# The eighth chunk of the expert gate-up product as three f32r products instead of one f32 product

**Profiler page.** How to read it: one execution, slowest core, us unless ns; L and a number is a source line. 1 busy time by engine, 2 the same in 40 slices (tenths; PEclk the granted TensorE clock), 3 DMA queues, 4 the chain that set the end, 5 groups by cost and what they waited for, 6 DMA issues and landing times.

```text
span 1257.1 us, 17300 instructions
## 1 busy us (share of the span) xinstructions
PE 1180.8 (94%) x5690; PEld 827.7 (66%) x5690; DVE 879.0 (70%) x1288; ACT 685.8 (55%) x1065; POOL 290.4 (23%) x281
## 2 busy tenths in 40 slices
PE   6899898999999999999999999999999999999098
PEld 3786676777774487456666666666666666666076
DVE  3524763345553534878898999899899989986885
ACT  4422332444442112156878887887888788786321
POOL 1012494000000004224223223222322322231010
PEclk9999898999998999999999999999999999999599
DMA  8402122310003025747999999999999999996781
GB/s 310 167 1 67 34 80 88 147 56 1 1 1 134 0 93 226 299 163 298 383 384 384 388 381 385 389 388 383 386 385 377 372 380 385 385 372 225 311 325 51
DMA packets 57101, 301.17 MB, mean 240 GB/s; under 512 B 10309, under 2 KB 22361, under 8 KB 38490
## 3 DMA queue, kind: packets, MB, share of 16 engines
q1 hardware_dynamic: 40802, 263.77, 55.0%
q0 software_dynamic: 14336, 33.58, 7.6%
q10 hardware_dynamic: 1912, 3.15, 0.7%
HBM read 285.78 MB, written 31.46 MB: 252 GB/s over the span
## 4 chain that ended last, share of the span: by engine, by line
PE 86%; DVE 6%; POOL 3%; ACT 2%; issue 2%; DMA 1%; SPq 0%; ACTq 0%; DVEq 0%; POOLq 0%
PE bank L1837 14%; PE bank L1810 9%; PE bank L1811 8%; PE bank L1812 8%; PE bank L1543 5%; PE bank L1697 5%; PE bank L1814 4%; PE bank L1919 4%; PE bank L1668 4%; PE bank L1721 3%; PE bank L1794 3%; PE bank L1746 2%; PE bank L1638 2%; PE bank L1643 2%; PE bank L1655 2%
## 5 line engine op out<-in xcount | busy, mean ns | idle before, releaser
L1350 DVE TENSOR_TENSOR gu_lo<-arena,gu_hi 128x2048 fp32r<-128x2048 f32 (+1 forms) x128 | 258.7, 2021 | 53.5 <-ACT gu_hi L890 53.4
L890 ACT ACTIVATE gu_hi<-arena 128x1024 fp32r<-128x1024 f32 (+1 forms) x192 | 226.5, 1203 | 26.1 <-PE bank L1746 14.1
L665 POOL DMA_INDIRECT y_rows<-arena,idx x64 | 112.3, 1755 | 417.5 <-ACT arena L921 410.3
L1810 PE MATMUL bank<-gu_hi,xT_hi 128*96 128x512 f32 x448 | 180.8, 404 | 0.0
L1811 PE MATMUL bank<-gu_lo,xT_hi 128*96 128x512 f32 x448 | 178.1, 398 | 0.0
L1812 PE MATMUL bank<-gu_hi,xT_lo 128*96 128x512 f32 x448 | 177.4, 396 | 0.0
L1356 DVE TENSOR_TENSOR w_lo<-arena,w_hi 128x2048 fp32r<-128x2048 f32 x64 | 146.4, 2287 | 2.8 <-ACT w_hi L897 2.8
L897 ACT ACTIVATE w_hi<-arena 128x2048 fp32r<-128x2048 f32 x64 | 122.2, 1909 | 0.0
L545 POOL TENSOR_SCALAR rtmp<-ssum 128x1 f32<-128x1 f32 x20 | 7.2, 359 | 401.6 <-ACT arena L864 281.9
L1812 PEld LDWEIGHTS bank<-gu_hi,xT_lo 128*96 128x96 f32 x448 | 72.9, 163 | 31.4 <-issue 0.5
L1810 PEld LDWEIGHTS bank<-gu_hi,xT_hi 128*96 128x96 f32 x448 | 73.1, 163 | 27.8 <-issue 0.3
(11 more groups left out here) (305 smaller groups left out, 2180.8 us busy)
## 6 DMA issues: line engine op xcount, KB each, us to landing
arena<-in_w_exp_gu SPq DMA_DIRECT2D x64, 2048.0 KB, 8.3
arena<-in_w_exp_down SPq DMA_DIRECT2D x64, 1024.0 KB, 8.8
arena<-y_rows SPq DMA_DIRECT2D x16, 1024.0 KB, 7.9
arena<-in_w_in SPq DMA_DIRECT2D x8, 1024.0 KB, 5.3
arena<-in_w_in SPq DMA_DIRECT2D x6, 960.0 KB, 20.8
arena<-in_x SPq DMA_DIRECT2D x8, 512.0 KB, 6.3
arena<-in_w_out SPq DMA_DIRECT2D x1, 4096.0 KB, 13.0
arena<-in_w_ple_gate SPq DMA_DIRECT2D x1, 4096.0 KB, 15.8
```

The source lines that it names most:

```text
L665: pool.indirect_dma_start(y_rows, bass.IndirectOffsetOnAxis(idx[:, i.s8, 1:2], 0), y_sb[0:SLOTS, i.s2], None, bounds_check=last_y, oob_is_ ...
L890: act.activation(gu_hi[h][:, k0 - base:k1 - base], w_gu[i.s4][:, k0:k1], ACT.Copy).then_inc(a_guhi, 1)
L1350: dve.tensor_tensor(gu_lo[i.s4][piece], w_gu[i.s4][:, k0:k1], gu_hi[piece].bitcast(f32), ALU.subtract).then_inc(v_gulo, 1)
L1810: mm(out_gu, xT_hi[:, k], upper, start=k == 0, stop=False)
```

**Starting point.**

- median of 3 runs: 1260.47 us (1256.66 to 1260.83)
- profiled execution: 1259.04 us, span 1257.1 us
- PE busy: 1180.8 us (94%)
- DVE busy: 879.0 us (70%)
- ACT busy: 685.8 us (55%)
- PE in the chain that ended last: 86%
- DMA: 301.17 MB, 240 GB/s mean

**Reference program.**

```python
gu = jnp.einsum('td,edf->tef', xt, w_exp_gu)      # 1024 -> 512 for each of 64 experts
g, u = jnp.split(gu, 2, axis=-1)
hid = jax.nn.silu(g) * u * ct[..., None]          # top 8 of 64 for each token
return jnp.einsum('tef,efd->td', hid, w_exp_down) # 256 -> 1024
```

**Patch.** The split of weights and of the turned rows covers all eight chunks, and the piece of the split that ended with chunk 7 ends with chunk 8. The third copy of the turned rows by ScalarE (`xT_last`) goes away, with the counts of its semaphore. The reuse of the last piece now waits for the end of the whole product (`pe_gu`). Two small buffers (`g_ple_b`, `b_ple_r`) move to make room, and the load of the second waits for the last gate-up product. The core of the diff:

```diff
-K_SPLIT = KD - 1
-HI_PIECES = ((0, 0, 2), (0, 2, 4), (1, 4, K_SPLIT))
-LO_PIECES = ((0, 4), (4, K_SPLIT))
+HI_PIECES = ((0, 0, 2), (0, 2, 4), (1, 4, KD))
+LO_PIECES = ((0, 4), (4, KD))
...
+            sp.wait_ge(pe_gu, E)
             sp.dma_start(b_ple_r[0:1], b_ple[0:1]).then_inc(d_ple, 16)
...
-                act.activation(xT_hi[:, T0_K:K_SPLIT], bank[1][:, 0:(K_SPLIT - T0_K) * SLOTS].rearrange("p (k s) -> p k s", s=SLOTS),
+                act.activation(xT_hi[:, T0_K:KD], bank[1][:, 0:(KD - T0_K) * SLOTS].rearrange("p (k s) -> p k s", s=SLOTS),
                                ACT.Copy).then_inc(a_xT, 1)
-                act.activation(xT_last, bank[1][:, (K_SPLIT - T0_K) * SLOTS:(KD - T0_K) * SLOTS], ACT.Copy).then_inc(a_xT, 1)
...
-                    act.wait_ge(pe_piece, NH * (i.n - 1) + piece + 1)
+                    if piece < NH - 1:
+                        act.wait_ge(pe_piece, (NH - 1) * (i.n - 1) + piece + 1)
+                    else:
+                        act.wait_ge(pe_gu, i.n)
...
-                dve.wait_ge(a_xT, 3 * i.n + 3)
-                dve.tensor_tensor(xT_lo[:, T0_K:K_SPLIT], bank[1][:, 0:(K_SPLIT - T0_K) * SLOTS].rearrange("p (k s) -> p k s", s=SLOTS),
-                                  xT_hi[:, T0_K:K_SPLIT].bitcast(f32), ALU.subtract).then_inc(v_xT, 1)
+                dve.wait_ge(a_xT, 2 * i.n + 2)
+                dve.tensor_tensor(xT_lo[:, T0_K:KD], bank[1][:, 0:(KD - T0_K) * SLOTS].rearrange("p (k s) -> p k s", s=SLOTS),
+                                  xT_hi[:, T0_K:KD].bitcast(f32), ALU.subtract).then_inc(v_xT, 1)
...
-                        ins = mm(out_gu, xT_lo[:, k], upper, start=False, stop=False)
-                    ins.then_inc(pe_piece, 1)
-                mm(out_gu, xT_last, w_gu[i.s4][:, K_SPLIT], start=False, stop=True).then_inc(pe_gu, 1)
+                        ins = mm(out_gu, xT_lo[:, k], upper, start=False, stop=k == KD - 1)
+                    ins.then_inc(pe_piece if piece < NH - 1 else pe_gu, 1)
```

More of the change, by code:

```diff
@@ L108, in build @@
                  for s in range(RING)]
-        xT_hi = split("xT_hi", 41856, K_SPLIT, SLOTS)
-        xT_lo = split("xT_lo", 42528, K_SPLIT, SLOTS)
+        xT_hi = split("xT_hi", 41856, KD, SLOTS)
+        xT_lo = split("xT_lo", 42624, KD, SLOTS)
         wo_hi = [split(f"wo_hi{i}", at, 2, D) for i, at in enumerate((39808, 41856, 26240, 28288))]
@@ L198, in build @@
         w_pg = view(8192, KD, D)
-        g_ple_b = view(37504, D)
-        b_ple_r = view(38528, D)
+        g_ple_b = view(38016, D)
+        b_ple_r = view(39040, D)
         slot_rank = view(49792, TILES_MAX * SLOTS)
@@ L205, in build @@
         xg = [view(at, D) for at in (39808, 40832, 46720, 47744)]
-        xT_last = view(43200, SLOTS)
         hid = view(43392, 2, FF)
@@ L1336, in xT_lower @@
             def xT_lower(i):
-                dve.wait_ge(a_xT, 3 * i.n + 1)
+                dve.wait_ge(a_xT, 2 * i.n + 1)
                 dve.tensor_tensor(xT_lo[:, 0:T0_K], bank[0][:, 0:T0_K * SLOTS].rearrange("p (k s) -> p k s", s=SLOTS),
                                   xT_hi[:, 0:T0_K].bitcast(f32), ALU.subtract).then_inc(v_xT, 1)
-                dve.wait_ge(a_xT, 3 * i.n + 3)
-                dve.tensor_tensor(xT_lo[:, T0_K:K_SPLIT], bank[1][:, 0:(K_SPLIT - T0_K) * SLOTS].rearrange("p (k s) -> p k s", s=SLOTS),
-                                  xT_hi[:, T0_K:K_SPLIT].bitcast(f32), ALU.subtract).then_inc(v_xT, 1)
+                dve.wait_ge(a_xT, 2 * i.n + 2)
+                dve.tensor_tensor(xT_lo[:, T0_K:KD], bank[1][:, 0:(KD - T0_K) * SLOTS].rearrange("p (k s) -> p k s", s=SLOTS),
+                                  xT_hi[:, T0_K:KD].bitcast(f32), ALU.subtract).then_inc(v_xT, 1)
             def gu_lower(i, piece):
@@ L1787, in turn @@
                 if not early(i, 1):
-                    pe.wait_ge(a_xT, 3 * i.n)
+                    pe.wait_ge(a_xT, 2 * i.n)
                     pe.wait_ge(v_xT, 2 * i.n)
@@ L1797, in gate_up @@
             def gate_up(i):
-                pe.wait_ge(a_xT, 3 * i.n + 3)
+                pe.wait_ge(a_xT, 2 * i.n + 2)
                 pe.wait_ge(v_xT, 2 * i.n + 2)
@@ L1819, in turn_hidden @@
                 if ahead is not None:
-                    pe.wait_ge(a_xT, 3 * ahead.n + 3)
+                    pe.wait_ge(a_xT, 2 * ahead.n + 2)
                     pe.wait_ge(v_xT, 2 * ahead.n + 2)
```

**Predicted.** TensorE, busy 150.00 of 150.00 us in the experts, was taken to set the pace: 1260.5 - 10.6 (shorter products) + 2 (waits at the hidden transposes) = 1252 us, range 1247.0 to 1263.0.

**After the run.** The edit hardly moved the run time (+0.45%).

| | before | after |
|---|---|---|
| median, 15 runs each | 1260.28 us (1256.66 to 1261.37) | 1264.98 us (1262.38 to 1267.28) |
| ratio | | 1.0045 [1.0035, 1.0056] |
| span of the profiled execution | 1257.1 us | 1264.7 us |
| PE busy, DVE busy, ACT busy | 1180.8, 879.0, 685.8 us | 1182.5, 912.2, 713.5 us |
| weights landed, us after issue (median, gate-up and down) | 8.3, 8.8 | 8.1, 8.8 |

The kernel became slower by 0.45%, some 5 us; a gain of about 8 us had been forecast.

A forecast was written before the change was run, and what follows sets the result against it.

The forecast's parts named there:

- Three f32r products: In TensorE's eighth chunk, three f32r products take 0.69 us against 0.86 for the f32 one: 0.17 us less per expert, 10.6 us in all.
- VectorE's loop still fits: On VectorE, 0.81 us idle ahead of the second half's split takes in 0.6 us more work, so the loop fits, barely.
- The margin of 1.07 us ahead of the hidden transposes: From the lower part of x (900.54) to TensorE's hidden-row transposes (901.61); about 1.0 us of it eaten, 2 us taken off.
- The ring of four weight buffers: In the weight loads, DMA share 1.01: the ring should absorb a 2% higher pace, perhaps without gain from transfers queued at the end.
- The way to slower that the prediction named: VectorE's loop becomes the bound, TensorE waits 0.3 us per expert at the hidden transposes, about 1269 us; slower had chance 0.14.
- The first steps: At the hidden-row transposes, some experts, the first above all, may wait a tenth or two for the lower part of x.

**Why the prediction was wrong.**

A step is the time for one expert, from the start of the transposes of the next expert's rows on TensorE to the next such start. Steps 0 to 7 and 56 to 62 are unrolled code, steps 8 to 55 a loop over eight steps, whose turn falls into the first of each eight. Landing is the time from the issue of a weight transfer to its end.

The main cause of the measured outcome is a wait that stands early in TensorE's instruction stream. The change makes the splits of the weights longer (the second half 2.29 us instead of 1.76 on VectorE, 1.92 instead of 1.50 on ScalarE), so the lower part of the next expert's rows is ready mostly 3.0 to 3.3 us into a step (2.5 to 2.6 in the step after a turn of the loop) instead of 2.39. The transposes of the hidden rows wait for it, and all that follows them in the stream with them. Against steps of 9.41 us, TensorE loses 11.9 us from the fifth expert to the last (566.7 us against 554.8 us in a kernel with the change, that wait gone and half of each gathered row left out), and gains 9.6 us by the shorter product (the same 554.8 against 564.4 us before): 2.3 us worse. The longer splits cost 2.6 us more in the first four steps. With the splits alone, and an f32 product kept for the eighth chunk, the kernel took 1271.2 us.

Point by point:

- Three f32r products cost 0.17 us less than the f32 one, 10.6 us in 64 experts: right in size (64 times 0.17 is 10.9; the 10.6 goes with 0.165). In the unrolled steps a step fell from 9.57 to 9.42 us. With TensorE's products changed alone, and the eighth chunk of the gate-up weights not loaded, 59 steps took 10.4 us less and the whole kernel 1250.4 us, 0.68% less than before.
- VectorE's loop still fits: right. It kept 0.25 us of idle time in a late step, and at 145.5 us busy of 150 it held nothing up once the wait was gone.
- The margin of 1.07 us ahead of the hidden transposes is eaten by about 1.0 us, some experts wait a tenth or two, 2 us in all: here the prediction failed. The lateness was sized well: 0.93 us (3.32 less 2.39). The margin wasn't: it was counted up to the start of those transposes, where a late step loses almost nothing (3.48 instead of 3.46 us into the step). The time is lost behind them, at the next product, since from the end of the wait to that product 0.8 us pass in the loop, and 1.4 us at its turn, while the array has work for 0.5 us. The stalls were 0.24 us for each step of the loop in the mean (9.65 less 9.41), 0.8 us at its turns, and 11.9 us in all from the fifth expert on, not 2. That the place of the wait does this was shown by giving the hidden rows a PSUM bank of their own, so that their transposes need no wait: the lower part came just as late, at 3.33 us, the product began 0.45 us behind it and on time, and the steps were 9.40 to 9.50 us until the weights began to come late. That the time behind the wait is the sequencer's is inferred: no engine ended that idle time in the trace, and in unrolled code, where the same transposes, small products and waits took 0.61 us, lower parts as late as 3.2 us cost 0.05 us at most. Which of the instructions take the 0.8 us is not resolved. The Trainium skill, TensorE: Matmul & The Clock Gate, Step-by-step: what each phase is for, has it that the sequencer takes the next instruction as soon as it has committed one to the engine. By that rule its lead over the array hides its own time; the trace agrees, with constant steps of 9.57 us while the wait ended 1.4 us ahead of the product (2.39 to 3.79).
- The ring of four weight buffers absorbs a pace that is 2% higher: this step failed too, though it didn't set the time of this kernel. With TensorE's products changed alone the landing of the gate-up weights grew from 10.1 to 21.5 us, and after 27 steps of 9.40 us the steps grew, to 9.72 us in the mean of steps 38 to 60; that kernel took 1262.4 us. A ring delays a lack of bandwidth, it doesn't pay for it. The two limits overlap: with the wait gone and the full traffic the kernel took 1266.5 us, with less traffic and the wait kept 1264.3 us, and only with both lifted 1253.2 us. So the forecast of 1252 us was out of reach by this change even with the wait mended.
- The way to slower that the prediction named, VectorE as the bound and a wait of 0.3 us for each expert at the hidden transposes, isn't what happened: VectorE wasn't full and those transposes began on time. That the stall of 0.24 us a step comes close to its 0.3 us is luck.
- The first steps: they were named for a tenth or two of waiting and cost 2.6 us together. There VectorE also builds the table of the overflow tiles; that the splits cause it is shown by the splits alone (53.4 us for four steps) and TensorE's products alone (49.9 us) against 50.45 us before. In the third and fourth step TensorE waited 0.56 and 2.83 us for the lower part of the rows and 0.32 us for that of the hidden rows, where the kernel before waited 2.57 us once; that is 1.1 of the 2.6 us. The rest wasn't followed.

**What to carry to other kernels.**

A wait holds every instruction behind it, so measure its margin from the time at which it ends to the first large piece of work behind it, add what the sequencer has to pass in between (here 0.6 us in unrolled code, 0.8 us in a loop, 1.4 us with the loop's branch), and put waits for late data directly ahead of the work that needs them. When a kernel's transfers are steady, look whether the time from issue to landing grows once an engine is made faster: here a ring of four buffers hid a lack of about 2% for some thirty steps, and the busy share of the DMA engines (1.00 at 359 GB/s, 1.01 at 381 GB/s) didn't show it. When two limits lie as near to each other as here, where steps of 9.4 us ran into both, test each with the other one lifted.

**What the runs showed of the hardware.**

- With 64 experts' weights streaming in, rows gathered and results scattered, the DMA engines carried at most 388 GB/s over stretches of 90 to 110 us, and once landing had grown to some 20 us, 371 to 381 GB/s. The Trainium skill, DMA: Bandwidth & Descriptors, Measured (HBM→SBUF, 128 partitions, SWDGE, issued from GpSimd), has 425 GB/s for one load of 16 MB; the 388 GB/s of this mix stay 9% under it.
- A turn of the loop over eight steps costs TensorE nothing while its sequencer is ahead (9.57 us like the others, in the kernel before), and about 0.6 us when it has just come out of a wait (10.20 against 9.58 us, in the kernel after).
- From the end of an awaited VectorE operation to the first large product behind two transposes, four small products and eight waits, 0.61 to 0.65 us pass in unrolled code, mostly 0.78 to 0.84 us inside the loop, and 1.36 to 1.41 us at its turn (all in the kernel after, in the steps in which the wait ended late).
- Each late step of the kernel after is mostly followed by one with little or no stall (9.75, 9.42, 9.74, 9.54 us), in which the lower part comes at 3.0 instead of 3.3 us: I take it that the stall gives VectorE time to catch up. The mean of the steps, 9.65 us, hides this.
